# Forming the low parts of two of twelve weight blocks with a negated copy and an adding DMA

## What was changed

In each feed-forward half-step, in the ten passes that run as a loop and its last turn, the blocks at places 2 and 8 of the twelve of a pass get their low part in another way. ScalarE, after its rounded copy, makes a second copy of the same block, rounded and negated, into a buffer of its own (`added_lo`, one for each of the two places). GpSimd then issues a DMA that adds `raw` onto that buffer in place. TensorE, and the load of block n + 3, wait for that DMA instead of for VectorE; VectorE skips these blocks. It is two blocks in each of 20 passes, 40 blocks in all.

```diff
+ADDED = (2, 8)
+
+def added_slot(n):
+    for base in (FFN1, FFN2):
+        if 8 <= n - base < FFN_BLOCKS - 4 and (n - base - 8) % 12 in ADDED:
+            return ADDED.index((n - base - 8) % 12)
+    return None
...
+        added_lo = sb("added_lo", [P, 2, BLK], F32R)
...
+        def wait_lo(engine, n, it=0):
+            k = added_slot(n)
+            if k is None:
+                engine.wait_ge(lo_ready, lo_count(n + 1) + (12 - len(ADDED)) * it)
+            else:
+                engine.wait_ge(lo_added[k], 16 * added_before(n + 1, k) + 16 * it)
...
         def load_block(sp, n, src, it=0):
             kt, c = src.shape[1], src.shape[2]
             if n >= RAW:
-                sp.wait_ge(lo_ready, n - RAW + 1 + 12 * it)
+                wait_lo(sp, n - RAW, it)
...
             nc.scalar.activation(whi[:, n % WHI, 0:wd], raw[:, n % RAW, 0:wd], ACT.Copy).then_inc(hi_ready, 1)
+            k = added_slot(n)
+            if k is not None:
+                if added_before(n, k):
+                    act.wait_ge(block_used, n - 12 + 1 + 12 * it)
+                nc.scalar.activation(added_lo[:, k, :], raw[:, n % RAW, :], ACT.Copy, scale=-1.0).then_inc(neg_ready[k], 1)
+
+        def add_lo(pool, n):
+            k = added_slot(n)
+            pool.wait_ge(neg_ready[k], added_before(n + 1, k))
+            pool.dma_start(f32(added_lo[:, k, :]), raw[:, n % RAW, :], accum_op=ALU.add).then_inc(lo_added[k], 16)
+
+        def pool_ffn(pool, B):
+            for n in range(B, B + FFN_BLOCKS):
+                if added_slot(n) is not None:
+                    add_lo(pool, n)
...
         def split_lo(dve, n, it=0):
-            if n >= BLOCKS:
+            if n >= BLOCKS or added_slot(n) is not None:
                 return
...
-            pe.wait_ge(lo_ready, n + 1 + 12 * it)
+            wait_lo(pe, n, it)
...
-                        nc.tensor.matmul(acc, a, wlo[:, n % WLO, c], start=False, stop=False)
+                        nc.tensor.matmul(acc, a, lo_part[:, c], start=False, stop=False)
```

More of the change, by code:

```diff
@@ L62, in win_block, with added_before, lo_count @@
     return WIN + 4 * ci if ci < NEARLY else WIN2 + 4 * (ci - NEARLY)
+ADDED = (2, 8)
[4 more added lines that the diff above has]
+    return None
+def added_before(n, k):
+    return sum(added_slot(m) == k for m in range(n))
+def lo_count(n):
+    return n - added_before(n, 0) - added_before(n, 1)
 def block_width(n):
@@ L280, in hybrid_layer @@
         hi_ready, lo_ready, block_used = map(sem, ("hi_ready", "lo_ready", "block_used"))
+        neg_ready, lo_added = [sem(f"neg_ready{k}") for k in range(2)], [sem(f"lo_added{k}") for k in range(2)]
         gains_turned, banks_read = sem("gains_turned"), sem("banks_read")
@@ L324, in hybrid_layer, with lo_of @@
         READ_FFN1, READ_OUT, READ_FFN2 = 2, 2 + 4 * NFF, 6 + 4 * NFF
+        def wait_lo(engine, n, it=0):
[4 more added lines that the diff above has]
+                engine.wait_ge(lo_added[k], 16 * added_before(n + 1, k) + 16 * it)
+        def lo_of(n):
+            return wlo[:, n % WLO, :] if added_slot(n) is None else added_lo[:, added_slot(n), :]
         def load_block(sp, n, src, it=0):
@@ L353, in products @@
         def products(pe, n, hi, lo, kts, banks, cols, first, last, it=0):
-            pe.wait_ge(lo_ready, n + 1 + 12 * it)
+            wait_lo(pe, n, it)
+            lo_part = lo_of(n)
             wd = cols * len(banks)
@@ L1105, in pool_aux @@
             power(rstd[:, 0:2], "minus_half", rstd_ready)
+            pool_ffn(pool, FFN1)
             pool.wait_ge(var_ready, 2)
@@ L1825, in last_products @@
             n = GATE + 15
-            pe.wait_ge(lo_ready, n + 1)
+            wait_lo(pe, n)
             for t in range(TT):
@@ L1909, in _ @@
                 power(rstd[:, 4 + 2 * k:6 + 2 * k], "minus_half", rstd_ready)
+                if k == 0:
+                    pool_ffn(pool, FFN2)
         @block.tensor
```

## The program it belongs to

```python
D_MODEL, SEQ, D_FF = 2048, 256, 5632

def swiglu(h, w_gate, w_up, w_down):
    return (jax.nn.silu(h @ w_gate) * (h @ w_up)) @ w_down

x = x + 0.5 * swiglu(rmsnorm(x, norm_ffn1[i]), w1_gate[i], w1_up[i], w1_down[i])
...                       # input projection, attention, RWKV-7, output projection
x = x + 0.5 * swiglu(rmsnorm(x, norm_ffn2[i]), w2_gate[i], w2_up[i], w2_down[i])
gate = jax.nn.sigmoid(rmsnorm(x, norm_ple[i]) @ w_ple_gate[i])
x = x + gate * (p[i] @ w_ple_proj[i])
```

## Where the time went without the edit

| what | value |
|---|---|
| device time, median of three runs | 2047.31 us |
| the profiled execution's own time: its span | 2045.4 us |
| TensorE (PE) busy | 2017.3 us, 99% of the span |
| VectorE (DVE) busy | 1142.9 us, 56% |
| ScalarE (ACT) busy | 869.0 us, 42% |
| GpSimd (POOL) busy | 134.9 us, 7% |
| mean granted TensorE clock | 0.999 of full speed |
| loads on the hardware queue | 361.47 MB, 54.9% of 16 engines' span |
| transfers on the software queue (GpSimd) | 11.15 MB, 1.8% |

### Its profile

How to read it: one execution, slowest core, us unless ns; L and a number is a source line. 1 busy time by engine, 2 the same in 40 slices (tenths; PEclk the granted TensorE clock), 3 DMA queues, 4 the chain that set the end, 5 groups by cost and what they waited for, 6 DMA issues and landing times.

```text
span 2045.4 us, 27608 instructions
## 1 busy us (share of the span) xinstructions
PE 2017.3 (99%) x11416; PEld 1683.9 (82%) x11416; DVE 1142.9 (56%) x1012; ACT 869.0 (42%) x847; POOL 134.9 (7%) x110
## 2 busy tenths in 40 slices
PE   8999999999999999999998999999999999999999
PEld 6888888888888889888787888888888888888887
DVE  4455545554555464756788545545554555545564
ACT  6333333333333345854344345333333333343353
POOL 0000000000000001344433000000000000000000
PEclk9999999999999999999999999999999999999999
DMA  7565555655655556667412556555656655555554
GB/s 262 186 195 195 185 185 191 198 185 187 195 193 185 191 155 215 201 196 221 123 41 70 190 165 206 185 186 194 193 185 190 195 189 187 193 195 185 186 185 144
DMA packets 190049, 373.62 MB, mean 183 GB/s; under 512 B 7110, under 2 KB 16962, under 8 KB 189980
## 3 DMA queue, kind: packets, MB, share of 16 engines
q1 hardware_dynamic: 186300, 361.47, 54.9%
q0 software_dynamic: 3680, 11.15, 1.8%
HBM read 363.94 MB, written 5.52 MB: 181 GB/s over the span
## 4 chain that ended last, share of the span: by engine, by line
PE 96%; DVE 2%; issue 0%; DMA 0%; ACT 0%; SPq 0%; DVEq 0%
PE PS L364 29%; PE PS L366 29%; PE PS L365 29%; PE PS L1341 3%; PE PS L421 1%; PE PS L385 1%; PE PS L1305 0%; DMA x_resid<-in_x 0%; DVE wlo L350 0%; DVE AB L1675 0%; PE PS L1412 0%; PE PS L1323 0%; PE PS L1279 0%; DVE AK L1675 0%; PE PS L1270 0%
## 5 line engine op out<-in xcount | busy, mean ns | idle before, releaser
L350 DVE TENSOR_TENSOR wlo<-raw,whi 128x2048 fp32r<-128x2048 f32 (+1 forms) x338 | 777.5, 2301 | 759.5 <-PE PS L366 755.5
L341 ACT ACTIVATE whi<-raw 128x2048 fp32r<-128x2048 f32 (+1 forms) x338 | 643.1, 1903 | 988.9 <-PE PS L366 983.9
L364 PE MATMUL PS<-whi,xT_hi 128*128 128x512 f32 (+2 forms) x1936 | 752.6, 389 | 0.0
L366 PE MATMUL PS<-whi,xT_lo 128*128 128x512 f32 (+2 forms) x1936 | 748.0, 386 | 0.0
L365 PE MATMUL PS<-wlo,xT_hi 128*128 128x512 f32 (+2 forms) x1936 | 747.5, 386 | 0.0
L366 PEld LDWEIGHTS PS<-whi,xT_lo 128*128 128x128 f32 x1936 | 363.5, 188 | 73.4
L364 PEld LDWEIGHTS PS<-whi,xT_hi 128*128 128x128 f32 x1936 | 363.6, 188 | 72.1 <-issue 0.4
L365 PEld LDWEIGHTS PS<-wlo,xT_hi 128*128 128x128 f32 x1936 | 363.7, 188 | 71.7
L364 PE MATMUL PS<-whi,hT_hi 128*128 128x512 f32 x680 | 264.8, 389 | 0.1
L366 PE MATMUL PS<-whi,hT_lo 128*128 128x512 f32 x680 | 264.6, 389 | 0.0
L365 PE MATMUL PS<-wlo,hT_hi 128*128 128x512 f32 x680 | 264.6, 389 | 0.0
(11 more groups left out here) (334 smaller groups left out, 1079.6 us busy)
## 6 DMA issues: line engine op xcount, KB each, us to landing
raw<-in_w_gate SPq DMA_DIRECT2D x88, 1024.0 KB, 5.2
raw<-in_w_up SPq DMA_DIRECT2D x88, 1024.0 KB, 5.2
raw<-in_w_down SPq DMA_DIRECT2D x88, 1024.0 KB, 5.1
raw<-in_w_in SPq DMA_DIRECT2D x28, 1024.0 KB, 5.6
raw<-in_w_out SPq DMA_DIRECT2D x16, 1024.0 KB, 5.1
raw<-in_w_ple_gate SPq DMA_DIRECT2D x16, 1024.0 KB, 5.1
raw<-in_w_q_b SPq DMA_DIRECT2D x3, 1024.0 KB, 5.5
z_scratch<-zst POOLq DMA_DIRECT2D x6, 512.0 KB, 3.2
```

Of the source, the lines that this page charges most:

```text
L341: nc.scalar.activation(whi[:, n % WHI, 0:wd], raw[:, n % RAW, 0:wd], ACT.Copy).then_inc(hi_ready, 1)
L350: nc.vector.tensor_tensor(wlo[:, n % WLO, 0:wd], raw[:, n % RAW, 0:wd], f32(whi[:, n % WHI, 0:wd]), ALU.subtract).then_inc(lo_ready, 1)
L364: nc.tensor.matmul(acc, a, whi[:, n % WHI, c], start=st, stop=False)
L366: ins = nc.tensor.matmul(acc, b, whi[:, n % WHI, c], start=False, stop=en)
```

## Timing with the edit

New time over old: 1.0854, so slower.

The kernel with the change takes 2221.86 us (median of four runs, 2216.73 to 2226.37) against 2047.3 us: a ratio of 1.0854, 95% interval 1.0837 to 1.087, so it is slower by 175 us. The profiled execution has a span of 2219.0 us, 173.6 us more than before.

What follows compares the result with a forecast made beforehand. The prediction took TensorE to bound the feed-forward loops; with no gain from VectorE, 40 waits of about 2.0 us added 80 us to 2047 us, giving 2127 us, between 2046 and 2210 us.

Steps and rivals of the forecast that it cites:

- Nothing of this lies on the path, so I see no gain: Feed-forward loops: 92 us taken from VectorE and a 1.92 us second ScalarE copy in idle time gain nothing.
- 10.88 us after the rounded copy begins: Added blocks: TensorE wants the low part then; two copies take 3.84 us, leaving 7.0 us for issue, transfer and semaphore.
- adds nothing through the load of block n + 3: Added blocks: the held raw buffer delays that load, but its copy is not due before block n is used.
- an add takes twice the engine time of a copy: Adding DMA: it also reads its destination, which was assumed to double the busy part to 6.4 us.
- the 3.2 us of a load: Loads in the feed-forward loops: time one keeps the DMA engines busy, at a DMA share of 0.58 and 5.44 us spacing.
- The wait of 2.0 us: Each added block: TensorE waits about 2.0 us, as the add and the load beside it exceed the 7.0 us left.
- the 2.6 us put down for the rest: Adding DMA's landing: 2.0 us of latency and 0.6 us for a later block's load running beside it.
- the 0.6 us for the load that runs beside the add: Adding DMA: a later block's load runs beside it for part of the time, said to cost 0.6 us more.
- 40 x 2.0 = 80 us in all: All 40 added blocks: TensorE's waits of about 2.0 us each make up the whole predicted loss, 80 us.
- The rival: Adding DMA runs at a plain copy's rate, lands within 7.0 us; time stays at 2047 us; chance within 0.2%: 0.32.
- The 512 KB row behind that rival: Profile row cited for a plain copy's rate: 512 KB within SBUF's reach landed in 3.2 us.

## Review

### Why the prediction was wrong

The prediction gave 2127 us, between 2046 and 2210 us; 2221.86 us were measured, 175 us slower and not 80. Its direction was right, and so was the cause that it named: nothing is gained from VectorE, and TensorE waits for adding DMAs that land late. It left out what these waits do to TensorE's clock, and took the wait too short at one of the two added blocks of a pass. The main cause of the measured outcome is the lateness. With the negated copy made ahead of the rounded one, so that the DMA starts earlier, and all of the added work still done, the kernel took 2051.65 us: about 170 of the 175 us went.

This table adds it up; each kernel's waits for the added DMA and its growth in PE busy time make up the growth of its span over 2045.4 us, to within 1 us. Places 2 and 8 are those of the two added blocks among the twelve of a pass. A fall is an added block some of whose matmuls last over 0.55 us in the timeline.

| kernel | span, us | waits, us | PE busy grew by, us | falls of the clock |
|---|---|---|---|---|
| the changed kernel | 2219.0 | 110.3 | 63.6 | 27 of 40 |
| load beside the add at place 2 issued sooner | 2148.6 | 70.4 | 33.7 | 12 of 40 |
| only place 8 | 2095.1 | 38.3 | 11.0 | 3 of 20 |
| plain copy instead of add | 2087.8 | 31.7 | 11.5 | none |
| negated copy first | 2049.9 | none | 3.6 | none |

Point by point:

- "Nothing of this lies on the path, so I see no gain" held. VectorE lost 92 us of work, and even with no wait left the kernel was not faster (2051.65 us).
- That TensorE would want the low part 10.88 us after the rounded copy begins, with 7.0 us left for the DMA, held: at a place 8 the two copies begin at 397.14 and TensorE had run dry by 407.98 us.
- That the late DMA, by holding a `raw` buffer, adds nothing through the load of block n + 3 held: among TensorE's waits there is none for a low part other than the added ones.
- That an add takes twice the engine time of a copy held: it moves 205 to 221 GB/s with the engines full, a plain copy 416. The Trainium skill (DMA: Bandwidth & Descriptors, "SDMA does more than copy") describes an add in the engine as a reduction of two streams. Half of the rate fits that. But the prediction doubled the 3.2 us of a load. By the software queue's share of the span, less that of the kernel before, an add keeps the engines busy for 5.1 us (10.8% of 2219.0 us less 1.8% of 2045.4 us, over 40) and not 6.4, and a copy within SBUF for 2.6 us.
- The wait of 2.0 us held at place 8 (1.94 us in the mean of 20), partly by luck: the add landed 8.7 us after its issue (median of 20) where 9.0 were forecast, as 6.4 us of engine time was 1.3 us too much, and the 2.6 us put down for the rest were 1.0 us too little (8.7 less 5.1 is 3.6).
- At place 2 the wait was 71.6 / 20 = 3.6 us. The term that was too small is the 0.6 us for the load that runs beside the add. The add's data does not move until that load is nearly through, and at place 2 the load is issued only 0.5 us ahead of the add: the data starts 4.5 us after the issue and lands after 10.6 us (medians of 20). With the load issued about a microsecond sooner, it starts after 2.5 us, and place 2 waited 1.6 us. This error is worth some 30 us: 110.3 us of waits instead of 80.
- The step that failed most is "40 x 2.0 = 80 us in all", which takes the wait as its whole cost. An idle TensorE also came back slower. In 27 of 40 blocks the granted clock fell to 0.50, 1.2 GHz, and matmuls came 0.43 us apart instead of 0.227. One such block lasted from 446.80 to 454.02 us, 7.22 us instead of 5.44, and seven at place 2 lasted 8.0 to 8.4 us. The 27 blocks took 200.9 us together, where 27 x 5.44 = 146.9 us: the falls are worth about 54 us. The Trainium skill (TensorE: Matmul & The Clock Gate, "The HAM clock gate") says that an idle array drops to 1.2 GHz, and gives 426.7 ns between matmuls of 512 columns at that clock. The trace agrees with both.
- The rival, a DMA at a copy's rate that never makes TensorE wait and leaves 2047 us, fails as well: with a plain copy in place of the add the kernel took 2089.62 us, as at place 2 the copy landed after 8.4 us (median of 20). The 512 KB row behind that rival is a store from SBUF to a tensor in DRAM, not a copy within SBUF.

Long waits always brought a fall. In the changed kernel each wait of 3.5 us or more was followed by one, 18 of 18, all at place 2; of the waits between 1.5 and 2.3 us, nine of 22 were. For these the length alone does not decide: with place 8 alone, one of 18 waits of 1.6 to 2.0 us was followed by a fall; with the plain copy, none of 18 waits of 1.4 to 1.95 us at place 2; with the load at place 2 issued sooner, 11 of 20 waits of 1.7 to 2.2 us at place 8. What else decides stays open. The long waits are why place 2 costs far more than place 8: with place 8 alone the kernel took 2096.91 us, 50 us above the kernel before, so adding place 2 cost another 125, the falls at place 8 that it brought (nine instead of three) included.

What is left of the 63.6 us, some 10 us, was not taken apart. The kernel with the plain copy shows that late blocks slow PE somewhat without a fall: 11.5 us for 24 waits. Of the 4.6 us that stay with the negated copy first the trace shows the place: its passes last 66.40 us instead of 66.18 while nothing waits for an add, as an added block takes 5.51 us instead of 5.44 and the block behind it 0.04 us more. No run tried what slows them.

### What to carry to other kernels

Before work moves from an idle engine to a DMA, compare its landing with the moment at which the bounding engine wants the data; an engine at half load can still be the one that is in time, as VectorE was by 3 us. Price an adding DMA at half the rate of a copy, as measured here, and ask which load is issued just ahead of it: here the add's data moved only when that load was nearly through. Where TensorE bounds the kernel, count a wait of some microseconds at more than its length, as its clock may fall behind it. If such a DMA is kept, issue it as soon as its source has landed, not after work that it doesn't need.

### What the runs showed of the hardware

TensorE was at 1.2 GHz even after short waits: behind waits of 1.82 to 2.21 us some blocks ran at half clock, 20 of the 40 at place 8 in two kernels, and others, behind waits as long, did not. With the add at place 8 alone, one of 18 waits of 1.6 to 2.0 us was followed by a fall. An add of 1 MB on GpSimd's queue moved nothing for 4.5 us when a load of 1 MB had been issued 0.5 us ahead of it, and for 2.7 us when the load was 1.5 us ahead (medians of 20). GpSimd's own issue of the 1 MB transfer took 0.86 us with the add and 0.53 us as a plain copy.
